# Memory's keys and values as plain fp32 products of raw tiles, and a new order of the first loads and folds

## The chip, the cores and the metric

The kernel runs on one NeuronCore of one Trainium2 chip. The metric is the device time of one execution in microseconds (us); lower is better. The kernel before took 2279.26 us (median of three runs, 2278.12 to 2281.49).

## What is computed

Two layers run one after the other on 256 tokens of width 2048. The first is a transformer block whose norms are shifted and scaled by columns of `mod = silu(c) @ w_ada + b_ada`; the second is a hybrid layer whose cross attention reads a memory of 256 rows. Only these parts matter here:

```
mod = silu(c) @ w_ada + b_ada            # w_ada is 2048 x 12288
h = rms_norm(x, g_norm1) * (1 + sc1) + sh1
proj = h @ w_in                          # w_in is 2048 x 3904
...
mem_n = rms_norm(mem, mem_norm_g)        # 256 x 2048
k = mem_n @ xa_wk                        # 2048 x 1024
v = mem_n @ xa_wv                        # 2048 x 1024
```

`sh1` and `sc1` are the first 4096 columns of `mod`. So `w_in`'s products can't begin until a third of `w_ada` has been read and summed, and the memory's keys and values, which need only `mem`, fill TensorE in the meantime. Everything is fp32 in DRAM.

## The kernel before, in words

All weights come through SBUF in pieces of 512 KB, loaded in an order written out by hand in strings: **g** is a weight tile (256 rows by 512 columns) that goes to one of four slots of `raw`, **b** a piece of `w_ada` (128 rows by 1024 columns) that goes to one of four slots of `ring`, **a** such a piece in a slot of `raw`. SyncE (SP) issues them one after the other (`load`, L389); each waits until its slot is free (`ring_used` for b, `raw_used` for g), and while SP waits nothing behind it is issued.

A **g** is a unit of work of three engines. ScalarE (ACT) copies the tile to `w_hi` as fp32r (`split`, L1171); VectorE (DVE) subtracts to get the rest, `w_lo` (L1784), and with that frees the raw slot; TensorE (PE) multiplies it in `multiply` (L547): for two halves of the tokens and two 128-row parts, the three products hi·hi, lo·hi and hi·lo, twelve matmuls of 128x512. The operand is held the same way, as `x_hi` and `x_lo`. Eight units make a block of 512 columns in a pair of PSUM banks, and memory's keys and values are four blocks, 32 units.

A **b** is a fold: DVE multiplies the piece by a column of `silu(c)` and adds it to `acc` or `acc_b` (L1804, the first of 16 by L1808). After 16 folds TensorE sums the accumulator over the partitions (`sum_ada`, L576) and DVE takes the sum with `b_ada` added (`take_ada`, L1825). Four such sums give `sh1` and `sc1`, and `comb` (L1895) is set from them after fold 64.

The first stage goes like this. `mem` (2 MB, loaded by ACT's queue into `m_tok`) is squared and scaled by its inverse root (`mean_square` L1235, L1249), turned over in eight chunks of four transposes (`turn_all`, L504), scaled by its gain and split into `x_hi` and `x_lo` (`high` L1187 and L1191, `low` L1831). Then TensorE multiplies memory's units. SP's order is `bbbbgggg`, sixteen b, 24 times `bbg`, `gggggggg`, then `w_in`'s first block. Fold 64 stands behind unit 23. `x` is scaled in the same time and turned by TensorE (L593), four chunks before memory's last four units. Because `x_hi` and `x_lo` hold memory's operand, ACT waits before it writes `x`'s first chunk there (L1279):

```
split("ggg")
act.wait_ge(units_multiplied, xa_end)
for k in range(0, KD, 2):
    high(x_hi[:, k:k + 2, :], ...
```

Before that DVE computes the rows that the second layer's state space branch needs, on 32 partitions: eleven small operations behind `comb` (L1897 to L1908) and 21 behind the sines (L1911 to L1931). `rel_line`, a table of position biases, is written by POOL's queue from `rb_line`, and `gate_row` is loaded by the same queue. `w_in` follows in eight blocks of eight units (the second one 320 columns wide); the names of its parts are `IN_ORDER`, B7 and G8.

Of the kernel before, what the change touches and what calls it, by code (L numbers as in the profile page):

```python
# [94 lines left out]
DOWN1_END = 32 + 64 + 10 + 32 + 6 * 16 + 4 * 12  # L95
# [71 lines left out]
def build(nc, t, out):  # L167

    ctx = ExitStack()
    with ctx:  # L170
# [50 lines left out]
        with ExitStack() as ph:  # L221
# [3 lines left out]
            k_tok = sb("k_tok", [P, TT, BW], stack=ph)  # L225
            junk0 = sb("junk0", [P, D], stack=ph)
# [97 lines left out]
        ring_used = sem("ring_used")  # L324
        raw_used, hi_ready, units_multiplied = sem("raw_used"), sem("hi_ready"), sem("units_multiplied")
# [51 lines left out]
        def _(sp):  # L377
# [10 lines left out]

            def load(seg, src=None):  # L389

                for kind in seg:
# [10 lines left out]
                    sp.wait_ge(raw_used, pl.at("raw", 1))  # L402
# [83 lines left out]
        def _(pe):  # L486
            pl = Place(pe, "pe", None)
            pe.sem_inc(units_multiplied, SLOTS)
            pe.sem_inc(raw_used, SLOTS)
# [89 lines left out]

            def turn_and_multiply(x, kinds, ready=None, between=None):  # L580
# [4 lines left out]

                def turn_chunk(u):
                    if u >= 4:
                        pe.wait_ge(chunks_taken, 2 + before + u - 3)
                    if ready:
                        ready(u)  # L590
                    for j in range(2):
                        for a in range(TT):
                            last = pe.transpose(psum[:, 4 + u % 4, (2 * j + a) * P:(2 * j + a + 1) * P],  # L593
                                                x[:, a, (2 * u + j) * P:(2 * u + j + 1) * P], ident[:, :])
                    last.then_inc(chunks_turned, 1)
                    pl.step("chunk")

                for u in range(4):
                    turn_chunk(u)
# [3 lines left out]
                for u in range(8):  # L603

                    pe.wait_ge(chunks_taken, 2 + before + u + 1)
                    multiply(kinds[u] if isinstance(kinds, list) else kinds)
                    if u + 4 < 8:
                        turn_chunk(u + 4)
# [8 lines left out]

            pe.wait_ge(small_in, 16 * SMALL_DMAS)
            pe.wait_ge(heads_spread, 1)
            pe.matmul(psum[:, 7, :], rb_wide[:, :], onehot[:, :], start=True, stop=True).then_inc(line_summed, 1)  # L620
            multiply("b" * KD)
            pe.wait_ge(mem_scaled, 2)
            turn_all(m_tok, KD)
            sum_ada()
            operand_ready()
# [527 lines left out]
        def _(act):  # L1153
            pl = Place(act, "act", act_link)
            act.dma_start(ident[:, :], t["ident"]).then_inc(c_in, 16)
            for name, source in WIDE_ROWS.items():
                at, n = ROWS[name]
                act.dma_start(v_rows[at:at + n, :], t[source].rearrange("(k n) -> k n", n=P)).then_inc(
                    c_in if name == "c" else wide_rows_in, 16)
            act.dma_start(b_rows[:, :], t["b_ada"].rearrange("(k n) -> k n", n=P)).then_inc(wide_rows_in, 16)  # L1160
            act.dma_start(m_tok[:, :, :], tok_view(t["mem_2"])).then_inc(mem_in, 16)
# [55 lines left out]

            def taken_count(p):
# [46 lines left out]
            split(S0 + S0)  # L1265
            copy_out(k_tok[:, :, 0:W], 4)
            split(S0 + S0)
            copy_out(mem_v[:, :, 0:W], 4)
            split(S0 + S0)
            copy_out(k_tok[:, :, W:2 * W], 4)  # L1270
            split(S0)
# [3 lines left out]
            act.activation(sm[:, 9, :], sm[:, 6, :], ACT.Sin, scale=0.5).then_inc(sines_set, 1)  # L1275
            act.wait_ge(comb_set, 1)
            xa_end = pl.n["unit"] + SLOTS
            split("ggg")
            act.wait_ge(units_multiplied, xa_end)  # L1279
            for k in range(0, KD, 2):  # L1280
                high(x_hi[:, k:k + 2, :], [comb[:, 0, k + j:k + j + 1] for j in range(2)], [mod_cols[:, 0, k + j:k + j + 1] for j in range(2)],
                     4 + k // 2 % 4)
                if k == 0:
                    split("g")
                elif k == 4:
                    copy_out(mem_v[:, :, W:2 * W], 4)
                elif k > 4:
                    split("g" if k < 14 else "")
# [483 lines left out]
        def _(dve):  # L1772
# [86 lines left out]
            work("bbbb")  # L1859
# [3 lines left out]
            work("bbbb")  # L1863
            dve.wait_ge(line_summed, 1)
# [1127 lines left out]
```

## Time and profile before

| | |
|---|---|
| median of the three runs | 2279.26 us |
| the three runs | 2278.12, 2279.26, 2281.49 us |
| span of the profiled execution | 2281.5 us |
| TensorE busy | 2130.0 us, 93% of the span |
| VectorE busy | 1549.0 us, 68% |
| ScalarE busy | 993.6 us, 44% |
| moved by DMA | 490.21 MB |

The span runs from the first instruction's start to the last one's end, and stands at the top of the three run times. In what follows a stretch is given in us from the span's start. A plain fp32 matmul has two records in this trace, an fp32r one a single record. Durations of matmuls are modelled and overlap, so the time from one's start to the next one's is what a stream of them costs.

### The profile page before, as it was taken

Reading aid. Unit: us, or ns where it says so; the run is one execution under the profiler, and the core shown is the slowest. Engines: PE = TensorE matmul, PEld = TensorE weight load, DVE = VectorE, ACT = ScalarE, POOL = GpSimd, SP = SyncE. Lnnn points to the kernel's source line nnn. Section 1 sums busy time; section 2 is a strip of 40 time slices with the busy share of each in tenths; the row PEclk is TensorE's granted clock in tenths of the full one; section 3 lists DMA queues with packets and bytes.
Section 4 is the critical chain, followed back from the end, with each engine's and each line's share of the span. In section 5 each row is a group of like instructions: output and inputs, shape, how many; then the busy total and the mean of one; then the engine's idle time right before and its main releaser. Section 6 shows DMA issues by size and latency. Waiting matters only on the chain.

```text
span 2281.5 us, 26429 instructions
## 1 busy us (share of the span) xinstructions
PE 2130.0 (93%) x9726; PEld 1734.1 (76%) x9726; DVE 1549.0 (68%) x1697; ACT 993.6 (44%) x1270; POOL 160.8 (7%) x225
## 2 busy tenths in 40 slices
PE   3789997768989999999999999998999999999997
PEld 2568886546778888888888888887787878888886
DVE  5889987666777764555555556489778788865554
ACT  5235545542353344334444455533443444444443
POOL 2000002100000000000000006130202000000000
PEclk9999998888999999999999999999999999999999
DMA  9997983428878876557666566655554655557653
GB/s 327 395 368 257 379 295 108 139 84 305 312 248 277 277 216 190 193 194 212 187 191 186 198 205 204 184 175 168 152 150 150 190 178 175 185 185 241 190 188 138
DMA packets 223265, 490.21 MB, mean 215 GB/s; under 512 B 15322, under 2 KB 17728, under 8 KB 221872
## 3 DMA queue, kind: packets, MB, share of 16 engines
q1 hardware_dynamic: 218080, 467.20, 62.8%
q0 software_dynamic: 4112, 17.16, 2.3%
q10 hardware_dynamic: 960, 4.35, 0.5%
q8 instruction: 71, 1.16, 0.2%
q14 instruction: 42, 0.34, 0.0%
HBM read 482.35 MB, written 6.29 MB: 214 GB/s over the span
## 4 chain that ended last, share of the span: by engine, by line
PE 70%; DVE 7%; ACT 3%; DMA 2%; issue 1%; POOL 0%; DVEq 0%; ACTq 0%; SPq 0%; POOLq 0%
PE psum L547 64%; DVE w_lo L1784 2%; DVE acc L1804 1%; ACT w_hi L1171 1%; DMA raw<-in_w_gate 1%; PE psum L909 1%; DMA raw<-in_w_out 1%; PE psum L949 1%; PE psum L717 1%; PE psum L504 1%; PE psum L742 0%; PE psum L961 0%; DVE st L2397 0%; PE psum L812 0%; ACT lg L1334 0%
## 5 line engine op out<-in xcount | busy, mean ns | idle before, releaser
L1784 DVE TENSOR_TENSOR w_lo<-raw,w_hi 128x1024 fp32r<-128x1024 f32 x698 | 857.0, 1235 | 591.6 <-ACT w_hi L1171 582.1
L1171 ACT ACTIVATE w_hi<-raw 128x1024 fp32r<-128x1024 f32 (+1 forms) x698 | 734.6, 1056 | 1100.3 <-PE psum L547 879.5
L547 PE MATMUL psum<-w_hi,x_hi 128*128 128x512 f32 (+1 forms) x2048 | 817.5, 399 | 40.5 <-DVE w_lo L1784 37.9
L547 PE MATMUL psum<-w_hi,x_lo 128*128 128x512 f32 (+1 forms) x2048 | 801.3, 391 | 0.0
L547 PE MATMUL psum<-w_lo,x_hi 128*128 128x512 f32 (+1 forms) x2048 | 801.2, 391 | 0.0
L547 PEld LDWEIGHTS psum<-w_hi,x_hi 128*128 128x128 f32 x2048 | 388.4, 190 | 138.7 <-DVE w_lo L1784 41.8
L547 PEld LDWEIGHTS psum<-w_lo,x_hi 128*128 128x128 f32 x2048 | 388.1, 189 | 82.1
L547 PEld LDWEIGHTS psum<-w_hi,x_lo 128*128 128x128 f32 x2048 | 388.9, 190 | 77.6 <-issue 1.0
L547 PE MATMUL psum<-w_hi,f_hi 128*128 128x512 f32 x352 | 137.8, 391 | 0.0
L547 PE MATMUL psum<-w_lo,f_hi 128*128 128x512 f32 x352 | 137.1, 390 | 0.0
L547 PE MATMUL psum<-w_hi,f_lo 128*128 128x512 f32 x352 | 137.0, 389 | 0.0
L1804 DVE SCALAR_TENSOR_TENSOR acc<-ring,c_act,acc 128x1024 f32<-128x1024 f32 x75 | 96.1, 1282 | 14.6 <-DMA ring<-in_w_ada 12.1
L1804 DVE SCALAR_TENSOR_TENSOR acc_b<-ring,c_act,acc_b 128x1024 f32<-128x1024 f32 x60 | 76.8, 1280 | 16.0 <-DMA ring<-in_w_ada 14.9
L547 PEld LDWEIGHTS psum<-w_lo,f_hi 128*128 128x128 f32 x352 | 66.1, 188 | 13.7
L547 PEld LDWEIGHTS psum<-w_hi,f_lo 128*128 128x128 f32 x352 | 66.1, 188 | 13.6
L547 PEld LDWEIGHTS psum<-w_hi,f_hi 128*128 128x128 f32 x352 | 66.1, 188 | 13.5
L547 PE MATMUL psum<-w_hi,yo_hi 128*128 128x512 f32 x192 | 75.2, 391 | 0.0
L547 PE MATMUL psum<-w_lo,yo_hi 128*128 128x512 f32 x192 | 74.7, 389 | 0.0
L547 PE MATMUL psum<-w_hi,yo_lo 128*128 128x512 f32 x192 | 74.7, 389 | 0.0
L1804 DVE SCALAR_TENSOR_TENSOR acc<-raw,c_act,acc 128x1024 f32<-128x1024 f32 x45 | 57.8, 1284 | 3.7 <-DMA raw<-in_w_ada 0.3
L547 PE MATMUL psum<-w_hi,m_hi 128*128 128x512 f32 x128 | 50.0, 391 | 0.0
L547 PE MATMUL psum<-w_lo,m_hi 128*128 128x512 f32 x128 | 49.8, 389 | 0.0
(368 smaller groups left out, 1715.2 us busy)
## 6 DMA issues: line engine op xcount, KB each, us to landing
raw<-in_w_in SPq DMA_DIRECT2D x264, 512.0 KB, 4.2
ring<-in_w_ada SPq DMA_DIRECT2D x144, 512.0 KB, 6.1
raw<-in_w_gate SPq DMA_DIRECT2D x88, 512.0 KB, 3.7
raw<-in_w_up SPq DMA_DIRECT2D x88, 512.0 KB, 3.8
raw<-in_w_down SPq DMA_DIRECT2D x88, 512.0 KB, 3.7
raw<-in_w_out SPq DMA_DIRECT2D x64, 512.0 KB, 3.7
raw<-in_w_ada SPq DMA_DIRECT2D x48, 512.0 KB, 4.4
raw<-in_w_branch SPq DMA_DIRECT2D x48, 512.0 KB, 4.1
```

The costliest lines, as they stand in the source:

```text
L504: last = pe.transpose(psum[0:src.shape[1], bank, j * P:j * P + r], src, ident[0:r, 0:r])
L547: last = pe.matmul(pair(b)[:, a, 0:width], x[:, k, cut], w[:, s, kk, 0:width], start=(u == 0 and kk == 0 and n == 0), stop=(u == units - 1 ...
L717: last = pe.matmul(psum[:, bank, i * P:(i + 1) * P], wT[:, kt * SEQ + i * P:kt * SEQ + (i + 1) * P], value(kt), start=(kt == 0), stop=(kt ...
L909: last = pe.transpose(to[:, j * P:(j + 1) * P], src, ident[:, :])
L949: last = pe.matmul(psum[:, 6 + j, ri * SEQ:(ri + 1) * SEQ], bT[rows, ri, f, :], uT[rows, f, :], start=True, stop=True)
L1171: act.activation(w_hi[:, s, :, 0:width], raw[:, r, :, 0:width], ACT.Copy).then_inc(hi_ready, 1)
L1784: dve.tensor_tensor(w_lo[:, s, :, 0:width], raw[:, r, :, 0:width], w_hi[:, s, :, 0:width].bitcast(F32), ALU.subtract).then_inc(raw_used, 1)
L1804: last = dve.scalar_tensor_tensor(to, src, c, to, ALU.mult, ALU.add)
```

## The change

Memory's units no longer pass ACT and DVE. A new `multiply_mem` waits for a tile's landing and multiplies the raw fp32 tile as it is, in four plain fp32 matmuls of 128x512, and its end frees the raw slot (`mem_used`, in the place of `raw_used`, for the first 36 raw loads). The operand is `mem_T`, a buffer of its own in plain fp32; the inverse root, a factor of each row of the result, is applied at the copy out (`copy_mem`), so `mem` is turned over raw. `mem`'s load stands in front of the other small loads of ACT's queue, and `x`'s is issued after memory's first chunk. `k_tok` takes the place of `m_tok`'s first half.

The orders are new as well: SP loads eight b before the first four g, then eight b, 24 times `bbg`, `gggg` and four b. TensorE sums the first three groups of folds behind units 8, 16 and 22 and the fourth behind unit 28. DVE's list has folds without `w_lo` between, with `take_ada(0)`, `(1)`, `(2)` and `(3)` behind folds 24, 36, 52 and 64, the eleven small operations behind fold 20 and the 21 others right behind `take_ada(1)`.

```diff
+MEM_UNITS = 4 * (D // 2 // P)
+MEM_ORDER = "bbbbbbbb" + "gggg" + "bbbbbbbb" + "bbg" * 24 + "gggg" + "bbbb"
+MEM_SUMS = {8: 0, 16: 1, 22: 2, 28: 3}
...
+            mem_T = sb("mem_T", [P, KD, SEQ], stack=ph)
+            k_tok = m_tok[:, 0, :].rearrange("p (a n) -> p a n", a=TT)
...
+                    s = pl.slot("raw", SLOTS)
+                    sp.wait_ge(mem_used, pl.at("raw", 1))
+                    name, k, c, width = next(src)
+                    sp.dma_start(raw[:, s, :, :], views[name][:, k:k + 2, c:c + width]).then_inc(landed[s], 16)
...
-            load("bbbbgggg", ahead)
-            load("b" * KD)
-            for m in range(3):
-                load(B2, ahead)
-            load(G8 + N0, ahead)
+            load_mem(MEM_ORDER, ahead)
+            load("gggg" + N0, ahead)
...
+            def multiply_mem(units):
+
+                for _ in range(units):
+                    n = pl.n["raw"]
+                    u, b, r = n % 8, pl.slot("block", 2), pl.slot("raw", SLOTS)
+                    if u == 0:
+                        pe.wait_ge(pair_taken[b], pl.n["block"] // 2 + 1)
+                    pe.wait_ge(landed[r], pl.landed())
+                    for a in range(TT):
+                        for kk in range(2):
+                            last = pe.matmul(pair(b)[:, a, :], mem_T[:, 2 * u + kk, a * P:(a + 1) * P], raw[:, r, kk, :],
+                                             start=(u == 0 and kk == 0), stop=(u == 7 and kk == 1))
+                    last.then_inc(mem_used, 1)
+                    pl.step("raw")
...
+                    if n + 1 in MEM_SUMS and MEM_SUMS[n + 1] < 3:
+                        sum_ada()
...
-            for m in range(3):
-                begin(x_hi, x_lo, 0, 8)
-                multiply(B2)
-                sum_ada()
-            begin(x_hi, x_lo, 0, 8)
-            multiply(G8[:4])
...
-            turn_and_multiply(x_tok, ["gb"] * 6 + ["g"] * 2, between=lambda: multiply(G8[4:]))
+            turn_and_multiply(x_tok, ["gb"] * 6 + ["g"] * 2, between=lambda: multiply_mem(4))
...
+            def copy_mem(dst, block):
+
+                p = pl.slot("block", 2)
+                act.wait_ge(mem_used, SLOTS + 8 * (block + 1))
+                for a in range(TT):
+                    last = act.activation(dst[:, a, :], pair(p)[:, a, :], ACT.Copy, scale=stats[:, 0, a:a + 1])
+                last.then_inc(pair_taken[p], 1)
...
+            work("b" * 4)
+            take_ada(0)
+            dve.wait_ge(line_summed, 1)
+            dve.tensor_copy(rb_line[:, :], psum[:, 7, :]).then_inc(line_set, 1)
+            work("b" * 4)
...
+            work("b" * 8)
+            take_ada(1)
             dve.wait_ge(sines_set, 1)
...
+            work("b" * 16)
+            take_ada(2)
+            work("b" * 12)
...
+            take_ada(3)
```

DVE's list in the changed program, from fold 20 to the small operations behind the second sum (L1846 and L1850 are folds, L1867 is `take_ada`, L1935 the copy of `rb_line`, L1943 the first of the 21 small operations):

```order
L1931 TENSOR_SCALAR ssm_rows<-ssm_rows 32x128
L1846 SCALAR_TENSOR_TENSOR acc<-ring,c_act,acc 128x1024 x4
L1867 TENSOR_TENSOR mod_cols<-psum,b_cols 128x8
L1935 COPY rb_line<-psum 128x512
L1846 SCALAR_TENSOR_TENSOR acc<-ring,c_act,acc 128x1024 x4
L1938 TENSOR_TENSOR lam<-lam 128x1
L1939 TENSOR_SCALAR lam<-lam 128x1
L1846 SCALAR_TENSOR_TENSOR acc<-ring,c_act,acc 128x1024 x4
L1850 TENSOR_SCALAR acc_b<-ring,c_act 128x1024
L1846 SCALAR_TENSOR_TENSOR acc_b<-ring,c_act,acc_b 128x1024 x3
L1867 TENSOR_TENSOR mod_cols<-psum,b_cols 128x8
L1943 TENSOR_SCALAR ssm_rows<-ssm_rows 32x128
```

In the kernel before, the same engine has at the second sum this (L1804 and L1808 are folds, L1784 `w_lo`, L1825 `take_ada`):

```order
L1808 TENSOR_SCALAR acc_b<-ring,c_act 128x1024
L1804 SCALAR_TENSOR_TENSOR acc_b<-ring,c_act,acc_b 128x1024
L1784 TENSOR_TENSOR w_lo<-raw,w_hi 128x1024
L1804 SCALAR_TENSOR_TENSOR acc_b<-ring,c_act,acc_b 128x1024 x2
L1784 TENSOR_TENSOR w_lo<-raw,w_hi 128x1024
L1825 TENSOR_TENSOR mod_cols<-psum,b_cols 128x8
```

The `w_lo` between the folds are gone, and behind the second `take_ada` stand the small operations, which were behind `comb`.

TensorE's list in the changed program, from memory's last four chunks to `w_in`'s first unit (L605 are the transposes, L620 memory's products, four to a unit, L593 the sums, L564 `w_in`'s products):

```order
L605 MATMUL psum<-ident,m_tok 128x128 x4
L620 MATMUL psum<-raw,mem_T 128x512 x16
L593 MATMUL psum<-ones,acc_b 128x1 x8
L666 MATMUL psum<-onehot,rb_wide 128x512
L620 MATMUL psum<-raw,mem_T 128x512 x32
L593 MATMUL psum<-ones,acc 128x1 x8
L620 MATMUL psum<-raw,mem_T 128x512 x24
L593 MATMUL psum<-ones,acc_b 128x1 x8
L620 MATMUL psum<-raw,mem_T 128x512 x24
L593 MATMUL psum<-ones,acc 128x1 x8
L605 MATMUL psum<-ident,x_tok 128x128 x16
L620 MATMUL psum<-raw,mem_T 128x512 x16
```

The second sum stands behind unit 16 (4, then 32 matmuls after the first sum's unit 8), the third behind unit 22, the fourth behind unit 28, and memory's last four units behind `x`'s first four chunks, as before.

## Rows read from the trace of the kernel before

**Rows 1.** The page: span, and busy time by engine.
```profile
span 2281.5 us, 26429 instructions
...
PE 2130.0 (93%) x9726; PEld 1734.1 (76%) x9726; DVE 1549.0 (68%) x1697; ACT 993.6 (44%) x1270; POOL 160.8 (7%) x225
```

**Rows 2.** Windows view: stretch, its length, busy by engine, clock, DMA share, GB/s.
```profile
0.00:30.00 30.00, 4.87 (x13) 2.53 (x13) 8.27 (x12) 10.45 (x12) 12.58 (x30) 1.00 0.95 355
30.00:60.00 30.00, 15.61 (x56) 12.11 (x57) 26.49 (x30) 22.25 (x33) 2.39 (x4) 1.00 0.87 286
60.00:90.00 30.00, 19.45 (x71) 14.24 (x70) 20.80 (x18) 6.35 (x6) 0.00 (x0) 0.83 1.02 402
90.00:150.00 60.00, 51.20 (x224) 38.25 (x223) 56.97 (x52) 18.40 (x18) 0.00 (x0) 1.00 1.03 413
150.00:182.00 32.00, 28.83 (x141) 24.11 (x142) 23.41 (x48) 15.54 (x20) 0.00 (x0) 0.99 0.62 215
182.00:207.00 25.00, 25.00 (x114) 20.26 (x113) 21.50 (x22) 17.68 (x29) 0.00 (x0) 0.95 0.86 291
```

**Rows 3.** Waits of TensorE, 181 to 365 us: engine, line, releaser; total, times, longest.
```profile
PE psum L547 <- DVE x_lo L1831: 2.5, 1, 2.5
PE psum L547 <- DVE w_lo L1784: 0.8, 2, 0.5
```

**Rows 4.** Timeline of DVE around fold 64 and `comb`: start, us, engine, line.
```profile
146.81 2.67 DVE L1804 SCALAR_TENSOR_TENSOR acc<-ring,c_act,acc 128x1024 f32<-128x1024 f32 x2
149.40 3.49 DVE L1784 TENSOR_TENSOR w_lo<-raw,w_hi 128x1024 fp32r<-128x1024 f32 x3
...
159.33 0.18 DVE L1895 SCALAR_TENSOR_TENSOR comb<-mod_cols,cols 128x16 f32<-128x16 f32 x1
```

**Rows 5.** Timeline of TensorE: memory's end, `w_in`'s first product, and its second block.
```profile
178.47 0.39 PE L547 MATMUL psum<-w_hi,x_lo 128*128 128x512 f32 x1
178.70 0.39 PE L547 MATMUL psum<-w_lo,x_hi 128*128 128x512 f32 x1
181.59 0.79 PE L547 MATMUL psum<-w_hi,x_hi 128*128 128x512 f32 x1 [2.50 <-DVE x_lo L1831]
...
206.89 0.49 PE L644 MATMUL psum<-ident,ssm_rows 32*128 32x32 f32 x5
```

**Rows 6.** Timeline of TensorE, two plain fp32 products of 128x512 (four records).
```profile
245.88 1.88 PE L573 MATMUL psum<-acc_b,ones 128*128 128x512 f32 x4
247.19 0.79 PE L547 MATMUL psum<-w_hi,x_hi 128*128 128x512 f32 x1
247.82 0.40 PE L547 MATMUL psum<-w_hi,x_lo 128*128 128x512 f32 x1
```

**Rows 7.** Timeline of TensorE: a sum of folds, `x`'s 16 transposes, one chunk.
```profile
153.54 1.84 PE L576 MATMUL psum<-ones,acc 128*128 128x1 f32 x16
...
166.27 1.91 PE L593 MATMUL psum<-ident,x_tok 128*128 128x128 f32 x16
...
185.83 0.60 PE L593 MATMUL psum<-ident,x_tok 128*128 128x128 f32 x4
```

**Rows 8.** Groups of DVE, 90 to 150 us: busy, mean ns, idle before.
```profile
L1784 DVE TENSOR_TENSOR w_lo<-raw,w_hi 128x1024 fp32r<-128x1024 f32 x16 | 19.5, 1218 | 0.0
L1804 DVE SCALAR_TENSOR_TENSOR acc<-ring,c_act,acc 128x1024 f32<-128x1024 f32 x15 | 19.3, 1284 | 1.3 <-DMA ring<-in_w_ada 0.5
```

**Rows 9.** Timeline: first and last of DVE's 21 small operations.
```profile
169.63 0.21 DVE L1911 TENSOR_SCALAR ssm_rows<-ssm_rows 32x128 f32<-32x128 f32 x1 [0.78 <-ACT ssm_rows L1275]
...
176.20 0.28 DVE L1931 TENSOR_TENSOR ssm_rows<-ssm_rows 32x128 f32<-32x128 f32 x1
```

**Rows 10.** DMA issues of the whole span: KB each, median us from issue to landing.
```profile
ring<-in_w_ada SPq DMA_DIRECT2D x144, 512.0 KB, 6.1
raw<-in_w_gate SPq DMA_DIRECT2D x88, 512.0 KB, 3.7
```

**Rows 11.** Windows of ten us inside the first stage, columns as in rows 2.
```profile
20.00:30.00 10.00, 4.01 (x10) 2.07 (x10) 2.57 (x2) 7.65 (x10) 1.18 (x3) 1.00 1.03 426
...
50.00:60.00 10.00, 7.64 (x27) 6.53 (x28) 7.79 (x8) 9.96 (x11) 2.39 (x4) 1.00 0.88 255
...
70.00:80.00 10.00, 6.14 (x17) 4.86 (x18) 7.73 (x8) 2.11 (x2) 0.00 (x0) 0.56 1.02 404
```

**Rows 12.** Timeline of TensorE behind an idle stretch of 8.8 us.
```profile
73.86 0.79 PE L547 MATMUL psum<-w_hi,x_hi 128*128 128x512 f32 x1 [8.77 <-DVE w_lo L1784]
74.45 0.63 PE L547 MATMUL psum<-w_hi,x_lo 128*128 128x512 f32 x1
74.88 0.63 PE L547 MATMUL psum<-w_lo,x_hi 128*128 128x512 f32 x1
```

More of the change, by code:

```diff
@@ L578, in sum_ada, with turn_chunk @@
                 pl.step("ada")
+            def turn_chunk(x, before, u, ready=None):
+                if u >= 4:
+                    pe.wait_ge(chunks_taken, 2 + before + u - 3)
+                if ready:
+                    ready(u)
+                for j in range(2):
+                    for a in range(TT):
+                        last = pe.transpose(psum[:, 4 + u % 4, (2 * j + a) * P:(2 * j + a + 1) * P],
+                                            x[:, a, (2 * u + j) * P:(2 * u + j + 1) * P], ident[:, :])
+                last.then_inc(chunks_turned, 1)
+                pl.step("chunk")
+            def multiply_mem(units):
[10 more added lines that the diff above has]
+                    last.then_inc(mem_used, 1)
+                    pl.step("raw")
+                    if u == 7:
+                        pl.step("block")
+                    if n + 1 in MEM_SUMS and MEM_SUMS[n + 1] < 3:
+                        sum_ada()
             def turn_and_multiply(x, kinds, ready=None, between=None):
@@ L584, in turn_and_multiply @@
                 pe.wait_ge(ada_taken, pl.at("ada", 1))
[L586 to L596, printed above, removed]
                 for u in range(4):
-                    turn_chunk(u)
+                    turn_chunk(x, before, u, ready)
                 if between:
@@ L607, in turn_and_multiply @@
                     if u + 4 < 8:
-                        turn_chunk(u + 4)
+                        turn_chunk(x, before, u + 4, ready)
             pe.wait_ge(c_in, 16 * 2)
@@ L616, in _ @@
             turn([b_rows[:, :], v_rows[:, :]])
+            pe.wait_ge(mem_in, 16)
+            operand_ready()
+            before_mem = pl.n["chunk"]
+            for u in range(4):
+                turn_chunk(m_tok, before_mem, u)
+            for u in range(8):
+                pe.wait_ge(chunks_taken, 2 + before_mem + u + 1)
+                multiply_mem(1)
+                if u + 4 < 8:
+                    turn_chunk(m_tok, before_mem, u + 4)
             pe.wait_ge(small_in, 16 * SMALL_DMAS)
@@ L1872, in row @@
                 return sm[:, k, :]
-            for k in range(0, KD, 2):
-                work("b")
-                low(x_hi[:, k:k + 2, :], x_lo[:, k:k + 2, :], True)
-            work("bbg" * 2)
-            take_ada(0)
-            pl.step("norm", 2)
-            work("bbg" * 6)
-            work("bbg" * 2)
-            take_ada(1)
-            pl.step("block", 4)
-            dve.wait_ge(lam_exp, 1)
-            link(dve.tensor_tensor(lam[:, 4:5], lam[:, 2:3], lam[:, 3:4], ALU.subtract))
-            link(dve.tensor_scalar(lam[:, 5:6], lam[:, 4:5], LAMBDA_INIT, -1.0, ALU.add, ALU.mult))
-            work("bbg" * 6)
-            work("bbg" * 2)
-            take_ada(2)
-            work("bbg" * 6)
-            work(S0)
-            take_ada(3)
-            dve.wait_ge(ada_taken, 1 + 4)
-            dve.scalar_tensor_tensor(comb[:, 0, :], mod_cols[:, 1, :], 1.0, col("g_norm1", 0, KD), ALU.add, ALU.mult).then_inc(comb_set, 1)
+            work("b" * 6)
+            pl.step("norm", 2)
+            work("b" * 4)
             dve.wait_ge(dt_ready, 1)
```

98 lines of the change are left out of this document (55 added, 43 removed).

## The prediction

> **What bounds the kernel now.** The page first: TensorE is busy for 93% of 2281.5 us [rows 1]. The windows by stage come next, since the change touches the first 207 us alone. Until 150 us TensorE is busy for 51 of 60 us at best, and the DMA engines are full, at 413 GB/s from 90 to 150 us [rows 2]. VectorE is nearly full too, 57 of 60 us. From 182 us on TensorE has no gap: in the 184 us from 181 to 365 it waits 3.3 us, 2.5 of them before `w_in`'s first product [rows 3]. So the time is set by when `w_in`'s products begin, 181.59 us in this execution [rows 5], and each us that this start moves should move the end by one, since only TensorE's own work stands behind it. The timeline shows what sets the start: fold 64 ends at 149.40 [rows 4], `comb` stands at 159.33, and memory's last product starts at 178.70 [rows 5]. The reader is to see two halves: up to fold 64 the transfers and VectorE set the pace, and behind it 32.2 us go by until `w_in`, in which TensorE works off memory's units.
>
> Prices. A 512 KB load at 413 GB/s is 1.27 us, so `bbg` is 3.81 us. An fp32r unit is twelve matmuls 0.227 us apart (178.47 to 178.70), 2.72 us [rows 5]. Plain fp32: the four records from 245.88 end 0.23 us ahead of the product at 247.82, so one record is 0.43 us, one product 0.86 and a memory unit of four 3.43 us [rows 6]. A sum of folds is 1.84 us, `x`'s first 16 transposes are 1.91, a later chunk 0.60 [rows 7]. A fold is 1.28 us, `w_lo` 1.22 [rows 8]. The 21 small operations take 6.85 us [rows 9]. A load lands 3.7 us after its issue on a queue with room, 6.1 on a full one [rows 10].
>
> A rule of the Trainium skill weighs on the unit's price. The row says 0.86 us for a plain product, under four times the 0.227 us of an fp32r one. By the Trainium skill ("FP8 and Floating Point Precision", TensorE Precision Notes), true fp32 takes four passes through the array. Counted as four fp32r matmuls this would make a unit 3.63 us, and the sum below about 1 us longer; the row decides.
>
> **Behind fold 64, a gain.** b 64 and tile 28 are neighbours in the queue, and the fold takes as long as the next load, so unit 28 can start when fold 64 ends, if TensorE is not behind. Then unit 28 (3.43), the fourth sum (1.84), `x`'s first chunks (1.91) and four units (13.7): 20.9 us, where it was 32.2. That gives **-11.3 us**. `comb`, four chunks of ACT and their `w_hi` lie beside those four units. The next thing that could be late is `w_in`'s tiles: the first slot comes free when unit 29 ends, 10.3 us before `w_in`, and the tile needs 6.1 us to land, 1.1 for `w_hi` and 1.2 for `w_lo`. That fits, so I cost it at nothing. `x_hi` is no longer shared with memory's operand, so the wait of 2.5 us and the slow first products go: `w_in`'s first block took 181.59 to 206.89, 25.3 us [rows 5], and needs 8 x 2.72 + 4 x 0.60 = 24.2: **-1.1 us**.
>
> **Up to fold 64, what is removed.** Memory's 32 `w_lo` and eight `x_lo` leave VectorE, and the first stage is then bound by transfers alone. From 90 to 150 us that gives almost nothing, since the transfers are full already. It gives something from 30 to 60 us, where only 286 GB/s moved [rows 2]: 30 x (413 - 286)/413 = 9.2 us. Of this the ten us from 50 on, at 255 GB/s [rows 11], are worth 3.8 us, and they hold POOL's transfers, which remain. So the gain is 5.4 to 9.2 us; I take the middle, **-7.3 us**. `mem`'s load in front and b 5 to 8 ahead of the first tiles only change which bytes come first: the first folds keep SP supplied, and I cost that at nothing; the 32 `w_hi` leave ScalarE, which was at 31% and is no bound.
>
> **Up to fold 64, what is added.** `take_ada` now makes VectorE wait for a sum that stands behind memory's units, and while it waits no ring slot comes free. SP issues in order, so no tile follows either. Three of these waits:
>
> The second is out of step. VectorE takes the sum behind fold 36; TensorE makes it behind unit 16, and tile 16 stands behind b 40 in the queue. Count from the end of fold 36. Without the wait, b 41 would be the eighth load behind b 36, so it lands 8 x 1.27 - 1.28 = 8.9 us later. With it: tile 16, the seventh, lands at 7.6; unit 16 3.43; the sum 1.84; `take_ada` some 0.2; then the 21 small operations, which now stand here, 6.85; fold 37 1.28. Only now is b 41 issued, on an empty queue, 3.7 to land: 24.9 us. The loss is **+16.0 us**. Behind VectorE SP waits, behind SP TensorE waits for tile 17, and nothing makes up for it, as the transfers are the bound.
>
> The first (fold 24, unit 8) is in step: tile 8 lands as fold 24 ends. Unit, sum, the small product for the bias line (0.86), the copy of its 512 columns (0.6, estimated as half a `w_lo` of 1024), fold 25 and landing are 11.7 us, less 8.9: **+2.8**. The third (fold 52, unit 22) has no line behind it: 10.3 less 8.9, **+1.4**. The fourth is counted above.
>
> **Clock.** The 8.8 us gap before 73.86 us was followed by products 0.43 us apart, half the pace [rows 12], and the granted clock of 70 to 80 us was 0.56 [rows 11], that is mostly the 1.2 GHz level. The long wait above leaves TensorE idle for longer still. One unit at half pace is 3.4 us late; five triples with 0.38 us of slack give 1.9 back before unit 22, so the third wait grows by **+1.5 us**.
>
> **Sum:** -11.3 - 1.1 - 7.3 + 16.0 + 2.8 + 1.4 + 1.5 = +2.0 us, on a span of 2281.5 us. The profiled execution stands at the top of the three runs, 2.2 us over their median, and the shift is applied to the median: 2279.3 + 2.0 = **2281.3 us**. What a measurement of this kernel can tell from no change is about 0.2%, 4.6 us, so this is "within".
>
> **Rivals.**
>
> *The transfers outrun the waits.* VectorE was 95% busy from 90 to 150 us, so 413 GB/s may be its limit and not the queues'. From 20 to 30 us, when it was nearly idle, 426 GB/s moved [rows 11]. By fold 64 some 102 loads' worth of bytes pass, 0.04 us less each, 4 us. With the whole 9.2 us of the early gap (another 1.9) and no lag from the clock (1.5) that is 7.4 us less: **2274 us**; if the line's transfers fit into the long pause as well, 2270. Against it: VectorE had 5% left and the DMA share stood at 1.03 in both stretches [rows 2, 11].
>
> *TensorE falls behind at half clock* (the other side). A unit at 1.2 GHz takes 6.9 us, and its triple 3.81, so from the moment units stay at that level TensorE sets the pace, and each costs 3.1 us more. It decides if, behind one of the pauses, more than one unit runs so. Three units more are 9.3 us, less nothing, since `take_ada` hands the lag to the transfers: **2291 us**. For it speaks the window of 60 to 90 us, with a mean clock of 0.83 around one gap [rows 2]. Against it: plain products leave TensorE with 10% idle time in a triple, so it should rise soon, as it did before 90 us. The Trainium skill ("TensorE: Matmul & The Clock Gate", Why this matters for your kernels) wants no idle gaps between bursts of matmuls, or the array falls back to its lower clock; by that rule this case would be the likelier one, and the trace agrees with the fall itself.
>
> *The tail does not shrink as counted.* `w_in`'s tiles may come late, as their slots come free one by one behind memory's last units, and each needs ACT, which is turning chunks. If the first product waits 2.5 us again [rows 3] and starts slow as before (1.1), with one more wait of a landing behind it (about 1.5), that is +5: **2286 us**.
>
> **Chances.** The forecast 0.55 (its own range 2276 to 2287, with the bounds of the early gain, 1.9 us either way, and of the landings, 2 us for each of two waits); outrunning transfers 0.19; half clock 0.17; the tail 0.09. The forecast gives 0.05 faster by over 0.2%, 0.39 within and 0.11 slower; the first rival 0.17 faster and 0.02 within; the second 0.17 slower; the third 0.07 slower and 0.02 within. Together 0.22 faster, 0.43 within, 0.35 slower. The range reaches into both sides, 2271 to 2293 us, and leaves out under 2 in 10.
>
> **What the profile after would show.** Right: memory's products about 0.43 us a record and 3.4 us a unit; a pause of about 16 us in SP's issues and in TensorE, once, with VectorE waiting some 12 us at the second `take_ada`; fold 64 at about 163 to 165 us; 21 us from there to `w_in`, and its first block 24.2 us long. Wrong: fold 64 before 155 us (the waits cost little), a record over 0.5 us with a granted clock of 1.00 (plain products are dearer), a mean clock under 0.8 from 110 to 160 us (the second rival), or a start of `w_in` whose shift does not reach the end (something behind 360 us takes or gives time, which I hold for unlikely).

## The result: 2292.2 us, 0.54% slower, and the profile after

The changed kernel took 2292.24 us (median of four runs, 2289.0 to 2294.83) against 2280.19 us for the kernel before; the ratio is 1.0054 (95% interval 1.0042 to 1.0066). That is slower by 12.1 us, where 2.0 us were forecast.

The page of the changed kernel, span and busy time by engine:

```profile
span 2293.1 us, 26072 instructions
...
PE 2144.2 (94%) x9598; PEld 1708.6 (75%) x9598; DVE 1508.5 (66%) x1657; ACT 952.5 (42%) x1232; POOL 163.1 (7%) x225
```

VectorE has 40 us less to do and ScalarE 41, and the span is 11.6 us longer. Read against [rows 1], busy time tells nothing here. The stages do. The windows view of the changed kernel, with the stretches of [rows 2] first and four stretches of ten us behind them (columns as there):

```profile
0.00:30.00 30.00, 8.30 (x27) 5.72 (x28) 10.75 (x14) 4.80 (x10) 12.60 (x28) 1.00 0.93 338
30.00:60.00 30.00, 22.20 (x59) 10.42 (x58) 20.20 (x27) 15.33 (x20) 3.62 (x5) 0.83 0.99 374
60.00:90.00 30.00, 23.02 (x59) 10.55 (x58) 14.66 (x16) 3.24 (x6) 0.87 (x1) 0.89 0.94 364
90.00:150.00 60.00, 43.43 (x118) 20.70 (x116) 30.22 (x41) 1.26 (x2) 0.00 (x0) 0.83 0.74 285
...
100.00:110.00 10.00, 8.96 (x33) 4.82 (x32) 0.97 (x3) 1.26 (x2) 0.00 (x0) 0.98 0.19 75
110.00:120.00 10.00, 0.00 (x0) 0.00 (x0) 9.30 (x23) 0.00 (x0) 0.00 (x0) 0.50 0.17 51
120.00:130.00 10.00, 4.47 (x6) 1.92 (x7) 6.42 (x5) 0.00 (x0) 0.00 (x0) 0.50 0.97 347
...
150.00:160.00 10.00, 7.52 (x21) 3.35 (x21) 7.76 (x7) 1.26 (x2) 0.00 (x0) 1.00 0.72 233
```

In the stage that is bound by transfers they moved 285 GB/s from 90 to 150 us, where it was 413. From 100 to 120 us the queues stand all but still, and in the last ten of these us TensorE does nothing at all. VectorE's timeline around the waits says why (start, us, engine, line; in brackets its idle time and what ended it):

```profile
69.47 0.17 DVE L1867 TENSOR_TENSOR mod_cols<-psum,b_cols 128x8 f32<-128x8 f32 x1 [5.37 <-PE psum L593]
...
92.43 2.67 DVE L1846 SCALAR_TENSOR_TENSOR acc_b<-ring,c_act,acc_b 128x1024 f32<-128x1024 f32 x2 [1.22 <-DMA ring<-in_w_ada]
109.00 0.17 DVE L1867 TENSOR_TENSOR mod_cols<-psum,b_cols 128x8 f32<-128x8 f32 x1 [13.89 <-PE psum L593]
115.85 6.83 DVE L1846 SCALAR_TENSOR_TENSOR acc_b<-ring,c_act,acc_b 128x1024 f32<-128x1024 f32 x5
...
150.58 0.17 DVE L1867 TENSOR_TENSOR mod_cols<-psum,b_cols 128x8 f32<-128x8 f32 x1 [5.26 <-PE psum L593]
...
169.90 2.67 DVE L1846 SCALAR_TENSOR_TENSOR acc<-ring,c_act,acc 128x1024 f32<-128x1024 f32 x2 [1.10 <-DMA ring<-in_w_ada]
```

The three waits of `take_ada` are there, 5.4, 13.9 and 5.3 us; behind the second stand the 21 small operations (109.17 to 115.85), and fold 64 ends at 172.57 us, not at 149.40 [rows 4]. SP's timeline shows what they do to the queue:

```profile
95.50 0.43 SPq L402 DMA_DIRECT2D raw<-in_xa_wv  x1
117.14 1.73 SPq L412 DMA_DIRECT2D ring<-in_w_ada  x2
```

For 21 us SP issues nothing, until fold 37 has freed a slot for b 41. TensorE's timeline has the other half:

```profile
107.12 1.84 PE L593 MATMUL psum<-ones,acc 128*128 128x1 f32 x16
125.53 23.34 PE L620 MATMUL psum<-raw,mem_T 128*128 128x512 f32 x48 [16.57 <-DMA raw<-in_xa_wk]
148.70 1.84 PE L593 MATMUL psum<-ones,acc_b 128*128 128x1 f32 x16
150.41 7.11 PE L620 MATMUL psum<-raw,mem_T 128*128 128x512 f32 x16
160.91 15.66 PE L620 MATMUL psum<-raw,mem_T 128*128 128x512 f32 x32 [3.40 <-DMA raw<-in_xa_wv]
176.41 1.84 PE L593 MATMUL psum<-ones,acc 128*128 128x1 f32 x16
178.60 1.94 PE L605 MATMUL psum<-ident,x_tok 128*128 128x128 f32 x16 [0.35 <-DVE mod_cols L1867]
...
193.71 0.80 PE L564 MATMUL psum<-w_hi,x_hi 128*128 128x512 f32 x1
...
217.94 0.49 PE L681 MATMUL psum<-ident,ssm_rows 32*128 32x32 f32 x5
```

TensorE waits 16.6 us for tile 17, the first load of a tile behind the pause. From fold 64 to `w_in`'s first product it is 21.1 us (172.57 to 193.71), and its first block takes 24.2 us. The second block starts at 217.94 instead of 206.89 [rows 5], 11.05 us later, and the span ends 11.6 us later: what the first stage lost reaches the end. The traces of the experiments below bear this out. In all eleven the second block starts between 186.45 and 217.94 us, and what stands behind that start takes 2070.6 to 2075.2 us. Two executions can thus differ by some 4 us behind the first stage, so a difference within that stage is read from the start of the second block and not from the span.

### The profile page after: what moved, and what is told of

Its sections match the earlier page's. It is cut to its first block, busy times and chain, and to the rows that moved or that the text cites. A ratio compares the mean times of both kernels' runs of the same rounds, so it can differ in the third digit from the quotient of the medians.

```text
span 2293.1 us, 26072 instructions
## 1 busy us (share of the span) xinstructions
PE 2144.2 (94%) x9598; PEld 1708.6 (75%) x9598; DVE 1508.5 (66%) x1657; ACT 952.5 (42%) x1232; POOL 163.1 (7%) x225
## 4 chain that ended last, share of the span: by engine, by line
PE 69%; DVE 7%; ACT 3%; DMA 2%; issue 1%; POOL 0%; DVEq 0%; ACTq 0%; SPq 0%; POOLq 0%
PE psum L564 64%; DVE w_lo L1826 2%; DMA raw<-in_w_gate 2%; ACT w_hi L1209 1%; DVE acc L1846 1%; PE psum L946 1%; PE psum L986 1%; PE psum L754 1%; PE psum L521 1%; DMA raw<-in_w_out 0%; PE psum L779 0%; PE psum L998 0%; DVE st L2436 0%; PE psum L849 0%; ACT lg L1376 0%
## 5 line engine op out<-in xcount | busy, mean ns | idle before, releaser
L1826 DVE TENSOR_TENSOR w_lo<-raw,w_hi 128x1024 fp32r<-128x1024 f32 x666 | 818.4, 1236 | 592.3 <-ACT w_hi L1209 581.9
L1209 ACT ACTIVATE w_hi<-raw 128x1024 fp32r<-128x1024 f32 (+1 forms) x666 | 700.9, 1056 | 1028.5 <-PE psum L564 858.4
L564 PE MATMUL psum<-w_hi,x_hi 128*128 128x512 f32 (+1 forms) x1920 | 762.0, 397 | 19.8 <-DVE w_lo L1826 19.5
L564 PE MATMUL psum<-w_lo,x_hi 128*128 128x512 f32 (+1 forms) x1920 | 749.2, 390 | 0.0
L564 PE MATMUL psum<-w_hi,x_lo 128*128 128x512 f32 (+1 forms) x1920 | 748.6, 390 | 0.0
L564 PEld LDWEIGHTS psum<-w_hi,x_hi 128*128 128x128 f32 x1920 | 362.6, 189 | 104.4 <-issue 19.6
L564 PEld LDWEIGHTS psum<-w_lo,x_hi 128*128 128x128 f32 x1920 | 362.1, 189 | 75.6
L564 PEld LDWEIGHTS psum<-w_hi,x_lo 128*128 128x128 f32 x1920 | 362.8, 189 | 72.5 <-issue 1.2
L620 PE MATMUL psum<-raw,mem_T 128*128 128x512 f32 x256 | 122.6, 638 | 34.7 <-DMA raw<-in_xa_wk 25.2
L564 PE MATMUL psum<-w_hi,f_hi 128*128 128x512 f32 x352 | 137.9, 392 | 0.0
L564 PE MATMUL psum<-w_lo,f_hi 128*128 128x512 f32 x352 | 137.3, 390 | 0.0
L564 PE MATMUL psum<-w_hi,f_lo 128*128 128x512 f32 x352 | 137.2, 390 | 0.0
L620 PEld LDWEIGHTS psum<-raw,mem_T 128*128 128x128 f32 x256 | 51.7, 207 | 99.9 <-issue 91.2
L1846 DVE SCALAR_TENSOR_TENSOR acc<-ring,c_act,acc 128x1024 f32<-128x1024 f32 x75 | 96.1, 1282 | 21.5 <-DMA ring<-in_w_ada 18.7
L1846 DVE SCALAR_TENSOR_TENSOR acc_b<-ring,c_act,acc_b 128x1024 f32<-128x1024 f32 x60 | 76.9, 1281 | 27.1 <-DMA ring<-in_w_ada 25.7
L564 PEld LDWEIGHTS psum<-w_lo,f_hi 128*128 128x128 f32 x352 | 66.1, 188 | 13.7
L564 PEld LDWEIGHTS psum<-w_hi,f_lo 128*128 128x128 f32 x352 | 66.2, 188 | 13.5
L564 PEld LDWEIGHTS psum<-w_hi,f_hi 128*128 128x128 f32 x352 | 66.1, 188 | 13.5
L564 PE MATMUL psum<-w_hi,yo_hi 128*128 128x512 f32 x192 | 75.2, 392 | 0.0
L564 PE MATMUL psum<-w_hi,yo_lo 128*128 128x512 f32 x192 | 74.8, 390 | 0.0
L564 PE MATMUL psum<-w_lo,yo_hi 128*128 128x512 f32 x192 | 74.8, 390 | 0.0
L1846 DVE SCALAR_TENSOR_TENSOR acc<-raw,c_act,acc 128x1024 f32<-128x1024 f32 x45 | 57.8, 1284 | 3.6
```

Of the source, the lines that this page charges most:

```text
L564: last = pe.matmul(pair(b)[:, a, 0:width], x[:, k, cut], w[:, s, kk, 0:width], start=(u == 0 and kk == 0 and n == 0), stop=(u == units - 1 ...
L620: last = pe.matmul(pair(b)[:, a, :], mem_T[:, 2 * u + kk, a * P:(a + 1) * P], raw[:, r, kk, :], start=(u == 0 and kk == 0), stop=(u == 7 a ...
L1209: act.activation(w_hi[:, s, :, 0:width], raw[:, r, :, 0:width], ACT.Copy).then_inc(hi_ready, 1)
L1826: dve.tensor_tensor(w_lo[:, s, :, 0:width], raw[:, r, :, 0:width], w_hi[:, s, :, 0:width].bitcast(F32), ALU.subtract).then_inc(raw_used, 1)
L1846: last = dve.scalar_tensor_tensor(to, src, c, to, ALU.mult, ALU.add)
```

## The experiments

All change the first stage alone, and each was timed beside the kernel before, whose median was then 2279.4 to 2281.0 us. The changed kernel was not timed again there, so a difference to its 2292.2 us goes across sessions, and one of a us or two decides nothing. Differences in us are between medians. The theory: **VectorE's waits for TensorE's sums stop the transfers, link by link**. The main rival: the new order of the loads or the dearer products cost the time, and the waits only take up slack.

### The wait in step, from VectorE's side

```diff
-            work("b" * 8)
+            work("b" * 12)
             take_ada(1)
...
-            work("b" * 16)
+            work("b" * 12)
             take_ada(2)
```

> One edit against the changed kernel (2292.2 us): VectorE takes the second sum behind fold 40, in step with unit 16, not behind fold 36; the 21 small operations move along. Theory (the waits of VectorE for TensorE's sums stop the transfers): VectorE's wait there falls from 13.9 to about 5 us, the pause of SP from 21 to about 13, fold 64 ends 8 us earlier, 2284 us. Rival (the new order of the loads and the raw products cost the time, and the pause only takes up slack that TensorE has anyway): 2291 us, within 1.5 us of the changed kernel.

Measured: 2286.2 us, ratio to before 1.0028 (1.0019 to 1.0037), 6.0 us less than the changed kernel. The wait, in VectorE's timeline:

```profile
107.69 0.17 DVE L1867 TENSOR_TENSOR mod_cols<-psum,b_cols 128x8 f32<-128x8 f32 x1 [5.27 <-PE psum L593]
```

It fell from 13.9 to 5.3 us, and SP's longest pause from 21.2 to 12.6. The wait is as foreseen, and the time is 2 us short of it. Its trace shows fold 64 at 163.08 us, 9.5 us sooner where 8 were foreseen, but it was the fastest of twelve executions and that of the changed kernel the slowest of four, so the medians stand. Where the 2 us went was not settled. A wait in step still stops the queue: SP pauses for 12.6 us, as the small operations stand behind the wait here too.

### The wait in step, from TensorE's side

```diff
-MEM_SUMS = {8: 0, 16: 1, 22: 2, 28: 3}
+MEM_SUMS = {8: 0, 14: 1, 22: 2, 28: 3}
```

> One number changed in the changed kernel (2292.2 us): TensorE makes the second sum behind unit 14 and not behind unit 16; VectorE still takes it behind fold 36, and tile 14 lands as fold 36 ends, so the two are in step. Theory (the second wait was long because the sum stood two units and six loads further on than the fold that waited for it): VectorE's wait falls from 13.9 to 5.3 us, and the time by 8 us, to 2284 us, about what moving the fold's side did (2286). Rival (the place of VectorE's wait in the stage is what counts, not the step between the two lists): 2290 us or more.

Measured: 2285.7 us, ratio 1.0020 (1.0011 to 1.0029), 6.5 us less. VectorE's timeline:

```profile
101.23 0.17 DVE L1867 TENSOR_TENSOR mod_cols<-psum,b_cols 128x8 f32<-128x8 f32 x1 [5.95 <-PE psum L593]
```

The same gain from the other list. So six loads of distance between the two lists cost some 6 us, whichever list is moved, and the place of VectorE's wait, behind fold 36 or 40, made no difference that can be told (2285.7 and 2286.2 us). VectorE waits 5.95 us, a little above the 5.3 foreseen, and SP still pauses for 13.3 us.

### The small operations behind `comb`

```diff
             work("b" * 8)
             take_ada(1)
+            work("b" * 16)
+            take_ada(2)
+            work("b" * 12)
...
+            take_ada(3)
+            dve.wait_ge(ada_taken, 1 + 4)
...
             dve.wait_ge(sines_set, 1)
...
             dve.tensor_tensor(row(21), row(21), row(22), ALU.mult).then_inc(steps_set, 1)
-            work("b" * 16)
-            take_ada(2)
-            work("b" * 12)
...
-            take_ada(3)
-            dve.wait_ge(ada_taken, 1 + 4)
...
```

The folds, the later sums and `comb` are written ahead of the 21 operations, which thus stand behind `comb`.

> One edit against the changed kernel (2292.2 us): the 21 small operations of VectorE go from behind the second take_ada to behind comb, where memory's last four units cover them. Theory (the pause is a chain, tile 16, unit 16, sum, small operations, fold 37, so each link counts in full): 6.7 us off, 2285.5 us. Rival (the small operations lie in a pause that is there anyway, as tiles or TensorE are late): no change, 2292 us, or slower by up to 3 us where they delay x's first chunk.

Measured: 2286.1 us, ratio 1.0022 (1.0013 to 1.0031), 6.1 us less. That is near the 6.7 us of the block, which thus stood in the chain with nearly its full length. Behind `comb` it delays little: VectorE is through with it at 178.3 us, and two operations later it waits 3.8 us for `w_in`'s first `w_hi`. The trace adds something: fold 64 ends 8.7 us sooner (163.84), but `w_in`'s first product starts only 5.4 us sooner (188.33). TensorE makes the fourth sum 5.5 us behind fold 64, where it was 3.8, and the transposes behind it take 2.92 us, where they took 1.94. TensorE is near to being the later of the two there.

### All three sums taken late

```diff
-            work("b" * 4)
+            work("b" * 10)
             take_ada(0)
             dve.wait_ge(line_summed, 1)
             dve.tensor_copy(rb_line[:, :], psum[:, 7, :]).then_inc(line_set, 1)
-            work("b" * 4)
+            work("b" * 2)
...
-            work("b" * 8)
+            work("b" * 14)
             take_ada(1)
...
-            work("b" * 16)
+            work("b" * 12)
             take_ada(2)
-            work("b" * 12)
+            work("b" * 6)
```

> Three edits against the changed kernel (2292.2 us): the first three take_ada go six folds behind the point at which they are in step, to folds 30, 46 and 58; the 21 small operations stay behind the second. Theory: all three waits are gone (2.8, about 13 and 4.5 us), and the small operations cost 6.85 + 1.28 + 3.7 - 8.9 = 2.9 us: about 2268 us, fold 64 near 148 us. Rival (TensorE with its plain products is the bound behind the waits, 3.43 us a unit and sums, against 3.81 us for a triple of loads): the waits go, but VectorE and SP then wait for raw slots, and at most 8 us come off, 2284 us.

Measured: 2271.2 us, ratio 0.9961 (0.9949 to 0.9974): faster than the kernel before, and 3 us above the 2268 expected. Fold 64 ends at 149.84 us, where 148 was expected; no sum makes VectorE wait up to there. And with the small operations behind `comb`:

> As the run before it, and the small operations behind comb too. Theory: no wait of VectorE for TensorE above 1 us up to fold 64, no pause of SP above 6 us, fold 64 near 145.5 us (172.5 less 2.8, 19.6 and 4.5), w_in's first product near 167 us, 2265 us: 15 us faster than the kernel before. Rival (TensorE is the bound): 2280 us or more.

Measured: 2266.3 us, ratio 0.9938 (0.9927 to 0.995), 26 us less than the changed kernel by moving VectorE's instructions alone. Windows and VectorE's timeline of this last kernel:

```profile
60.00:90.00 30.00, 27.06 (x71) 12.51 (x71) 16.11 (x17) 3.24 (x6) 0.87 (x1) 0.94 1.03 411
90.00:150.00 60.00, 59.52 (x167) 27.66 (x166) 37.82 (x32) 2.53 (x4) 0.00 (x0) 1.00 1.00 398
```

```profile
111.42 0.16 DVE L1867 TENSOR_TENSOR mod_cols<-psum,b_cols 128x8 f32<-128x8 f32 x1
...
142.88 2.67 DVE L1846 SCALAR_TENSOR_TENSOR acc<-ring,c_act,acc 128x1024 f32<-128x1024 f32 x2 [1.11 <-DMA ring<-in_w_ada]
```

The second `take_ada` waits for nothing, the transfers are back at 398 to 411 GB/s, and fold 64 ends at 145.55 us (145.5 expected). SP's longest pause up to there is 5.1 us. The main rival falls: the order of the loads and the products are the same as in the changed kernel. But TensorE is now busy for 59.5 of 60 us, so two bounds are close together here.

### TensorE kept busy through the pause

```diff
+                    if n + 1 == 16:
+                        for _ in range(18):
+                            pe.matmul(psum[:, 5, :], ones[:, :], mem_T[:, 0:2, :].rearrange("p k t -> p (k t)"), start=True, stop=True)
```

This adds products whose result is read by nobody.

> One addition to the changed kernel (2292.2 us): behind the second sum TensorE makes 18 plain products of 128x512 of ones and mem_T into a bank that nobody reads, about 15.5 us, so that it is busy through most of the long pause. Theory of the clock (the third wait was 5.3 us and not 2, as unit 17 and its neighbours ran at half pace behind the pause): units 17 to 22 take 20.6 us and not 23.3, the third wait falls by 2.7 us, 2289.5 us. Rival (the transfers alone set the pace there): 2292 us, no change.

Measured: 2290.3 us, ratio 1.0062 (1.0048 to 1.0076). The medians lie 2.0 us apart, but the two ratios to before overlap (1.0054 and 1.0062), so the time alone decides nothing. The timeline says more of the clock:

```profile
123.47 3.67 PE L620 MATMUL psum<-raw,mem_T 128*128 128x512 f32 x8 [0.62 <-DMA raw<-in_xa_wk]
127.39 18.82 PE L620 MATMUL psum<-raw,mem_T 128*128 128x512 f32 x40 [0.26 <-DMA raw<-in_xa_wk]
146.05 1.84 PE L593 MATMUL psum<-ones,acc_b 128*128 128x1 f32 x16
```

Units 17 to 22 start at 123.47 and end with the sum's start at 146.05: 22.6 us, with small waits for tiles in between, where it was 23.2 (125.53 to 148.70). The clock was 1.00 instead of 0.50 at the start, and yet only 0.6 us came of it here. From SP's first issue behind the pause to the taking of the third sum it is 32.5 us (115.47 to 147.93), where it was 33.4 (117.14 to 150.58), so 1.0 us. And VectorE's third wait is as long as before, 5.34 us for 5.26:

```profile
147.93 0.17 DVE L1870 TENSOR_TENSOR mod_cols<-psum,b_cols 128x8 f32<-128x8 f32 x1 [5.34 <-PE psum L593]
```

So the premise of this run, a wait lengthened by the clock from 2 us to 5.3, was wrong. A unit (3.43 us) and a sum (1.84) make 5.3 us, which is the length of a wait in step, and it is 5.3 to 5.8 us in every kernel that takes the third sum behind fold 52.

### Tiles sooner

Against the kernel with late sums and the small operations behind `comb` (2266.3 us):

```diff
-MEM_ORDER = "bbbbbbbb" + "gggg" + "bbbbbbbb" + "bbg" * 24 + "gggg" + "bbbb"
+MEM_ORDER = "bbbbbbbb" + "gggg" + "bbbbg" * 2 + "bbg" * 22 + "bbbb" + "gggg" + "bbbb"
```

> One edit against the kernel with late take_ada and the small operations behind comb (2266.3 us): behind the first four tiles SP's order is twice bbbbg, then 22 times bbg, four b, four g, four b, so that tiles 5 and on come up to six loads sooner and all of memory's first 28 tiles stand ahead of the last four b. Theory (once the waits are gone, TensorE is the bound from 50 us on, and its 9.2 us wait for tile 5 is what is left): that wait falls to about 2 us and the start of w_in's products by 3 to 4 us, as fold 64 at 145.5 us is then the later of the two, 2263 us. Rival (the transfers are still the bound, and the order of equal loads changes nothing): 2266 us.

Measured: 2266.4 us, ratio 0.9945 (0.9932 to 0.9959), no change. The wait for tile 5 was gone, as wanted (9.2 us before, 1.9 are left at the next tile), but fold 64 ends at 144.43 us, only 1.1 us sooner. The rival of this run, that the transfers are still the bound there, had foreseen 2266 us, and it holds. TensorE's timeline:

```profile
119.93 21.20 PE L620 MATMUL psum<-raw,mem_T 128*128 128x512 f32 x48
144.49 3.58 PE L593 MATMUL psum<-ones,acc 128*128 128x1 f32 x16 [3.36 <-DVE acc L1846]
148.42 3.65 PE L605 MATMUL psum<-ident,x_tok 128*128 128x128 f32 x16 [0.35 <-DVE mod_cols L1867]
```

TensorE is now early, waits 3.4 us for fold 64, and makes the sum and the transposes at half pace behind that gap (3.58 and 3.65 us, where the changed kernel took 1.84 and 1.94). In the kernel compared with, the sum took 1.84 us but the transposes 3.39, so only the sum's slowness is new.

### Two of memory's last units before the sum

```diff
-MEM_ORDER = "bbbbbbbb" + "gggg" + "bbbbg" * 2 + "bbg" * 22 + "bbbb" + "gggg" + "bbbb"
+MEM_ORDER = "bbbbbbbb" + "gggg" + "bbbbg" * 2 + "bbg" * 22 + "bbg" * 2 + "gg" + "bbbb"
...
-            multiply_mem(20)
+            multiply_mem(22)
...
-            turn_and_multiply(x_tok, ["gb"] * 6 + ["g"] * 2, between=lambda: multiply_mem(4))
+            turn_and_multiply(x_tok, ["gb"] * 6 + ["g"] * 2, between=lambda: multiply_mem(2))
```

> Against the kernel with tiles sooner (2266.4 us), in which TensorE stood still for 3.4 us before fold 64 came: two of memory's last four units are made before the fourth sum, and their tiles are loaded ahead of the last two pairs of b; two units are left between x's first chunks and w_in. Theory (fold 64 is the bound there, and whatever stands behind it counts in full): fold 64 comes two loads, 2.5 us, later, the stretch behind it is 6.9 us and a cold start shorter, w_in's first product near 160 us instead of 166.5, 2260 us. Rival (x's chunks, by ACT, and w_in's first tiles set the start as soon as less than four units cover them): 2265 us.

Measured: **2259.8 us, ratio 0.9910** (0.9895 to 0.9925), faster than both kernels, by 20 and by 32 us. TensorE's timeline:

```profile
150.10 1.84 PE L593 MATMUL psum<-ones,acc 128*128 128x1 f32 x16
152.29 2.95 PE L605 MATMUL psum<-ident,x_tok 128*128 128x128 f32 x16 [0.35 <-DVE mod_cols L1867]
155.03 7.74 PE L620 MATMUL psum<-raw,mem_T 128*128 128x512 f32 x16
162.21 0.79 PE L564 MATMUL psum<-w_hi,x_hi 128*128 128x512 f32 x1
```

The start came at 162.2 us instead of the 160 expected: unit 30 ended 3.4 us behind fold 64 (146.72), and the transposes took 2.95 us. By the edit b 64 stands one load further back, behind 29 tiles and not 28, where the expectation said two; fold 64 came 2.3 us later.

### `x` waits for memory again

Against the kernel with late sums and the small operations behind `comb`:

```diff
             act.wait_ge(comb_set, 1)
+            act.wait_ge(mem_used, SLOTS + MEM_UNITS)
             for k in range(0, KD, 2):
```

> One wait added to the kernel with late take_ada and the small operations behind comb (2266.3 us): ACT writes x's first chunk only when memory's 32nd unit has ended, as the shared buffer forced it to in the kernel before. Theory (memory's operand in a buffer of its own is worth the gap ahead of w_in's first product and the slow start behind it): the first chunk, its rest and w_lo take some 3 to 4 us behind memory's end, and the next ones come at ACT's pace, so 4 to 6 us longer, 2271 us. Rival (the shorter tail came only from fewer units being left behind fold 64): within 1.5 us, 2267 us.

Measured: 2273.5 us, ratio 0.9978 (0.9968 to 0.9988), 7.2 us more. Its TensorE timeline:

```profile
163.78 3.60 PE L620 MATMUL psum<-raw,mem_T 128*128 128x512 f32 x8
171.82 0.76 PE L564 MATMUL psum<-w_hi,x_hi 128*128 128x512 f32 x1 [4.44 <-DVE w_lo L1827]
172.38 0.63 PE L564 MATMUL psum<-w_hi,x_lo 128*128 128x512 f32 x1
```

A gap of 4.4 us, and products 0.43 us apart behind it. In the traces the second block starts 5.1 us later (197.26 for 192.20). So the buffer of its own for memory's operand is worth 5 us by the traces and 7 by the medians, where 4 to 6 were expected.

## Why the prediction was right or wrong, point by point

**The bound** (the start of `w_in`'s products, and each us of it reaches the end): right, 11.05 us at the second block, 11.6 at the end, and in all eleven traces what stands behind that start takes the same time within 4.6 us.

**Behind fold 64** (-11.3 and -1.1 us): right. The stretch is 21.1 us, 20.9 were counted; the first block 24.2, as counted. The plain record was 0.43 us and a unit 3.43.

**Up to fold 64** the sum said +14.4 us, and it was +23.2 (149.40 to 172.57). This is the part that failed, and in sizes, not in kind. By stretches: up to fold 36 the sum had -4.5 us (-7.3 + 2.8), and it was -1.0 (95.10 for 96.14); from there to fold 49 +16.0, and it was +19.6 (a lead of 1.0 turned into 138.86 against 120.30); from fold 49 to 64 +2.9, and it was +4.6. Three terms:

- *The early gain*, taken at -7.3 us. By the windows, 60 us had moved (338 + 374) x 30 against (355 + 286) x 30, 2.1 MB more, worth 5.2 us at 413 GB/s. The ten us from 50 on, of which the prediction doubted the gain, gave the most (419 GB/s for 255). From 30 to 50 us, of which it doubted nothing, the queues moved 367 and 336 GB/s and not 413, though 97% busy. Why is open; the last section shows that `x`'s load beside them was not the reason.
- *The order*, which the prediction counted at nothing. In SP's list b 64 stood behind 25 tiles before, and now it stands behind 27, and b 36 is two tiles further back as well. By count two loads are 2.5 us. The prediction compared which bytes come first and not how many stand ahead of a fold. No run changes this alone, so its price is an estimate. With the first wait as counted the early part comes to -5.2 + 2.5 + 2.8 = +0.1 us, against the -1.0 measured.
- *The waits*. The second cost 19.6 us. VectorE waited 13.9 us, where the links of the prediction add up to 13.1, and the small operations took 6.7. SP issued b 41 22.0 us behind fold 36's end (21.2 counted). The prediction had its landing at 24.9 us decide, but VectorE had four more folds to do first, and fold 41 started at 26.2 us. From there to fold 49 another 2.3 us were lost, in which the folds wait for loads again, as the transfers come back slowly (last section). By transfers alone, (75 + 51 + 347) x 10 against 413 x 30 is 7.7 MB, 18.5 us. The third was counted at 1.4 + 1.5 and cost 4.6. The 1.5 stood for a wait made longer by the clock, and that step was wrong: the wait was 5.26 us, the length in step, and 5.34 with TensorE kept busy. What was lost is in the transfers, 233 GB/s from 150 to 160 us, which is worth 4.4 us at 413.

**The rivals.** Transfers that outrun the waits: did not happen, 410 to 418 GB/s was the most in any ten us from 80 us on. TensorE behind at half clock: the clock did fall (0.50 from 110 to 130 us), but it was at 1.00 again from 132 us, within or just behind the first unit, and where it was priced at 9 us, the traces show 0.6 to 1.0. The prediction's sign for this rival, a mean clock under 0.8 from 110 to 160 us, stood at its limit (0.80), since the pause itself fills 15.5 of these 50 us at a clock of 0.50: it could not tell this rival from a long pause. The time of this rival, 2291 us, is near the one measured, and its mechanism is not the one that made it. The tail: shrank as counted.

**The signs** of the prediction: the record, the unit, the 21 us and the 24.2 us came as named. The pause of SP was 21.2 us for about 16, VectorE's wait 13.9 for some 12, and fold 64 came at 172.57 us and not at 163 to 165. The pause of TensorE was 16.6 us, as named.

**The conclusion** of the prediction, "within", was wrong: the three stretches up to fold 64 came out 3.5, 3.6 and 1.7 us above the sum, and that carries it from +2 to about +11, of which the second block shows 11.05. The range held it, 2292 of 2293, but only just, and it was drawn that wide for the rivals and not for these three sizes. That it held was in part luck.

## What to carry to other kernels

When one engine frees the slots of a queue, a wait put into its list can stop everything behind that queue. Write down for each such wait how many loads stand between what the waiter has consumed and what the awaited result needs, and how long the result takes from there. Six loads apart, SP stood still for 21.2 us. In step, where VectorE waited 5.3 us with four slots in the ring, it still did for 5.8 and 7.5 us, and the windows around these pauses show 233 and 271 GB/s. Work put behind the wait is added to the stop. Here the same sums taken some six folds later brought back 21 us, and the small operations, moved from behind the wait, another 5. When the waits are gone, ask which of the two bounds is ahead at the end of the stage: the last 6.7 us came from moving two units, with their loads, across the point where TensorE had to wait for fold 64.

## What was unexpected of the hardware

A queue that had stood empty took some time to come back. In the stretches of two us from SP's first issue behind the pause, the changed kernel moved 92, 242, 327, 376 and 364 GB/s, where 413 is the rate of a full stage. In the kernel with TensorE kept busy it was 92, 227, 340, 375 and 389, so TensorE's clock has no part in it, and the other kernels with a long pause show the same climb. In the third stretch the DMA share is already 0.92. A high share is thus no proof of a full rate.

The same shows at the start. From 30 to 50 us the share was 0.97 at 367 and 336 GB/s. The second stream is not the reason: `x`'s load was issued at 23.78 us and landed 11.5 us later, and from 30 to 36 us, with both queues at work, 419 GB/s moved, while from 40 to 50 us SP's queue alone moved 336. What these us have in common with those behind a pause may be that few loads are under way, since SP's list has only b there and the ring has four slots; no run tests this. The windows of the changed kernel:

```profile
30.00:36.00 6.00, 6.00 (x22) 3.04 (x21) 1.33 (x2) 1.68 (x4) 0.00 (x0) 1.00 1.01 419
36.00:40.00 4.00, 4.00 (x14) 2.02 (x13) 3.86 (x5) 0.84 (x2) 0.00 (x0) 1.00 0.91 289
40.00:50.00 10.00, 2.53 (x9) 1.07 (x7) 7.35 (x7) 7.37 (x10) 1.08 (x2) 0.74 0.97 336
...
117.14:119.14 2.00, 0.00 (x0) 0.00 (x0) 1.81 (x2) 0.00 (x0) 0.00 (x0) 0.50 0.43 92
119.14:121.14 2.00, 0.00 (x0) 0.00 (x0) 1.90 (x2) 0.00 (x0) 0.00 (x0) 0.50 0.81 242
121.14:123.14 2.00, 0.00 (x0) 0.00 (x0) 1.44 (x2) 0.00 (x0) 0.00 (x0) 0.50 0.92 327
```

In the kernel with tiles sooner, the sum behind a gap of 3.4 us and the 16 transposes behind it ran at half pace (3.58 us for 1.84, 3.65 for 1.94), at a granted clock of 0.50. The transposes can be slow without such a gap: in the fastest kernel the sum took 1.84 us and the transposes 2.95, at a clock of 0.67 from 152 to 155 us, with TensorE idle for only 0.35 us between them, while in the changed kernel the same two took 1.84 and 1.94 at 1.00. What makes the difference is open.
